# DMA transposes in the retention and the attention of a hybrid encoder block on 8 cores, with paced x loads and split key-value weights

### Which function is being tuned?

```python
h = rmsnorm(x, norm_g)
rq, rk, rv, rg, aq, ak, av, ag, mr, ma = split(h @ w_in)        # 1024 -> 7680 columns
ret = group_norm(retention_fwd(rq, rk, rv) + retention_bwd(rq, rk, rv))   # 4 heads, chunks of 128
y_r = (silu(rg) * ret) @ w_ret_o
aq, ak = rmsnorm_per_head(aq), rmsnorm_per_head(ak)              # 16 query heads, 4 key heads, d = 64
att = window_attention(aq, ak, av, sink)                         # 128-query blocks, 3 key blocks, ALiBi
y_a = (silu(ag) * att) @ w_attn_o
out = x + (sigmoid(mr) * y_r + sigmoid(ma) * y_a) @ w_out
```

### What was edited?

Four things are done.

1. The transposes `kt`, `z`, `tq` and `ta` are taken out of the filler lists; SyncE issues one DMA transpose for each instead, straight from SBUF to SBUF. The ScalarE copies go with them. A buffer that waited for TensorE's transpose (`tn`, `qn`, `att`) now waits for the DMA's landing.
2. The group norm of a chunk is placed after the third filler of its second list, no longer after the last; the gating products become calls of their own.
3. An x load of the state stage waits in addition for the key product of 13 tiles before; ScalarE's squares run ahead by less at the start; the first three own tiles are loaded from inside the state stage.
4. The key-value weights are loaded in eight parts (tiles 40 to 82) instead of one load at tile 24.

```diff
@@ state
+            if t == 91:
+                for q in range(3):
+                    i = row_of(q)
+                    e.dma_start(out=xf[q], in_=x_d[128 * i:128 * (i + 1), :]).then_inc(d_xf[q], 16)
...
             if s >= RX:
                 e.wait_ge(t_j, 8 * ((s - RX) // 8) + 8)
+                e.wait_ge(t_k, s - 12)
...
-            if s == 24:
-                e.dma_start(out=w_kv, in_=win_v[:, :, C_RK:C_RK + 1536]).then_inc(d_wkv, 16)
+            if s >= 40 and s % 6 == 4 and s <= 82:
+                k = (s - 40) // 6
+                e.dma_start(out=w_kv[:, k, :], in_=win_v[:, k, C_RK:C_RK + 1536]).then_inc(d_wkv, 16)
...
-        for s in range(1, LEAD):
-            square(s)
+        square(1)
+        done = 2
...
-            if t + LEAD < NO:
-                square(t + LEAD)
-            elif t + LEAD < NO + 3:
-                own_square(e, t + LEAD - NO)
+            while done < NO + 3 and done <= min(t + LEAD, 2 * t + 2):
+                if done < NO:
+                    square(done)
+                else:
+                    own_square(e, done - NO)
+                done += 1
@@ retention
-            z = [("z", i - 1)] if i else []
-            kt = [("kt", i + 2)] if i + 2 < NOWN else []
             if t == 0:
-                FB[i] = z + kt + qs + g
+                FB[i] = qs + g
             else:
                 FA[i] = g[0:1]
-                FB[i] = g[1:2] + z + g[2:3] + kt + qs + g[3:]
+                FB[i] = g[1:3] + qs + g[3:]
...
+    def sp_ret(e):
+        def keys(n):
+            if n >= 2:
+                e.wait_ge(t_sc, n - 1)
+            e.dma_start_transpose(out=kTr[n % 2], in_=k_tok[:, n, :]).then_inc(d_kt[n % 2], 16)
+
+        e.wait_ge(a_sq2, NI)
+        e.wait_ge(a_p, 29)
+        keys(1)
+        e.wait_ge(a_p, 31)
+        keys(0)
+        for n in range(NOWN):
+            if n + 2 < NOWN:
+                keys(n + 2)
+            e.wait_ge(a_tn, n + 1)
+            e.dma_start_transpose(out=retn(n), in_=tn).then_inc(d_rt[n % 2], 16)
...
         def group_norm(n):
             e.wait_ge(v_nmr, n + 1)
             if n >= 1:
-                e.wait_ge(t_z, n)
+                retn_there(e, n - 1)
...
-            for g in FB[i]:
+            for j, g in enumerate(FB[i]):
                 if g[0] == "ro":
                     act_ret_out(e, g[1], banks[r_bank(g)])
                 else:
                     act_ret_filler(e, g)
-            group_norm(i)
+                if j == 2:
+                    group_norm(i)
+            if len(FB[i]) < 3:
+                group_norm(i)
@@ attention
-                F[s + 1].append(("ta", n - 1))
-                if n + 1 < NOWN:
-                    F[s + 1].append(("tq", n + 1))
...
-    PRO = [("q", 0), ("ag", 0), ("q", 1), ("ag", 1), ("q", 2), ("tq", 0), ("ag", 2), ("q", 3), ("ag", 3), ("tq", 1)]
-    EPI = [("ta", NOWN - 1)] + branch_order(3)
+    PRO = [("q", 0), ("ag", 0), ("q", 1), ("ag", 1), ("q", 2), ("ag", 2), ("q", 3), ("ag", 3)]
+    EPI = branch_order(3)
...
             if s % 6 == 0:
-                e.wait_ge(a_qt, n + 1)
+                queries_there(e, n)
...
             if c == 0 and n:
-                e.wait_ge(t_ta, n)
+                att_there(e, n - 1)
...
+    def sp_att(e):
+        def queries(n):
+            e.wait_ge(v_qn, 2 * n + 2)
...
+            e.dma_start_transpose(out=qTb[n % 2].rearrange("p c g t -> p (c g) t"), in_=qn).then_inc(d_qt[n % 2], 16)
+
+        def attention(n):
+            e.wait_ge(v_att, 2 * n + 2)
+            if n and n % 4 == 0:
+                e.wait_ge(v_g, 2 * n)
+            e.dma_start_transpose(out=attT[:, :, 128 * (n % 4):128 * (n % 4 + 1)], in_=att).then_inc(d_ta[n % 2], 16)
+
+        queries(0)
+        queries(1)
+        for n in range(NOWN):
+            if n:
+                attention(n - 1)
+                if n + 1 < NOWN:
+                    queries(n + 1)
+        attention(LAST)
...
             if i >= 2:
-                e.wait_ge(t_qt, i // 2)
+                queries_there(e, i // 2 - 1)
```

More of the change, by code:

```diff
@@ L246, in own_normalise, with row_of, hT_of @@
                                op0=ALU.mult, op1=ALU.mult).then_inc(v_hn, 1)
+    def row_of(q):
+        return NT - 1 if q == 0 else NOWN if q == 1 else 17 - q
+    def hT_of(q):
+        return hT_halo[:, :, 0:128] if q == 0 else hT_halo[:, :, 128:256] if q == 1 else hT_tile(17 - q)
     def sp_state(e):
@@ L253, in sp_state @@
         e.dma_start(out=oblk, in_=const_d[:, cidx["oblk"] * 128:(cidx["oblk"] + 1) * 128]).then_inc(d_oblk, 16)
+        e.wait_ge(v_w, 1)
         for t in range(XT0, NO, 2):
+            if t == 91:
+                for q in range(3):
+                    i = row_of(q)
+                    e.dma_start(out=xf[q], in_=x_d[128 * i:128 * (i + 1), :]).then_inc(d_xf[q], 16)
             m = (t - XT0) // 2
@@ L460, in build @@
     PS_BKV = [6, 7]
[L462 to L466, removed]
     def sp_own(e):
[L469 to L472, removed]
+        for q in range(3, NI):
+            e.wait_ge(v_hn, q - 2)
             i = row_of(q)
@@ L638, in bwd_kv @@
             o.then_inc(t_bkv, 1)
-        e.wait_ge(d_wkv, 16)
+        e.wait_ge(d_wkv, 128)
         e.wait_ge(v_kp, NO)
@@ L683, in build @@
     d_wro = sem("d_wro")
-    t_kq, a_kq, t_q, a_q, v_q = sem("t_kq"), sem("a_kq"), sem("t_q"), sem("a_q"), sem("v_q")
+    d_kt, d_rt = [sem("d_kt%d" % j) for j in range(2)], [sem("d_rt%d" % j) for j in range(2)]
+    t_q, a_q, v_q = sem("t_q"), sem("a_q"), sem("v_q")
     a_pf, p_kf, t_kv, t_sc, v_su, v_at = sem("a_pf"), sem("p_kf"), sem("t_kv"), sem("t_sc"), sem("v_su"), sem("v_at")
     t_o, v_st, v_mv, v_rsin, p_rs, v_nmr = sem("t_o"), sem("v_st"), sem("v_mv"), sem("v_rsin"), sem("p_rs"), sem("v_nmr")
-    a_tn, t_z, a_z = sem("a_tn"), sem("t_z"), sem("a_z")
+    a_tn = sem("a_tn")
     t_rg, a_rg, v_rg, v_gr, p_gr = sem("t_rg"), sem("a_rg"), sem("v_rg"), sem("v_gr"), sem("p_gr")
@@ L715, in ret_fillers @@
                 qs = [("qp", i + 3)]
-            z = [("z", i - 1)] if i else []
-            kt = [("kt", i + 2)] if i + 2 < NOWN else []
             if t == 0:
-                FB[i] = z + kt + qs + g
+                FB[i] = qs + g
             else:
                 FA[i] = g[0:1]
-                FB[i] = g[1:2] + z + g[2:3] + kt + qs + g[3:]
+                FB[i] = g[1:3] + qs + g[3:]
         return FA, FB
     FA, FB = ret_fillers()
-    RPRO = [("kt", 1), ("qp", 0), ("qp", 1), ("kt", 0)]
-    r_order = RPRO + [g for i in range(NOWN) for g in FA[i] + FB[i]] + [("z", LAST)]
+    RPRO = [("qp", 0), ("qp", 1)]
+    r_order = RPRO + [g for i in range(NOWN) for g in FA[i] + FB[i]]
     r_place = {g: u for u, g in enumerate(r_order)}
@@ L731, in r_bank, with keys_there, retn_there @@
         return PS_R[r_place[g] % 4]
-    def r_seq(kind, i):
-        return (1 - i if i < 2 else i) if kind == "kt" else i
+    def keys_there(e, n):
+        e.wait_ge(d_kt[n % 2], 16 * (n // 2 + 1))
+    def retn_there(e, n):
+        e.wait_ge(d_rt[n % 2], 16 * (n // 2 + 1))
     def r_free(e, g):
@@ L749, in r_read @@
         kind, i = g
[L750 to L754, removed]
+        if kind == "qp":
             e.wait_ge(v_q, i + 1)
@@ L780, in scores @@
         def scores(n):
-            e.wait_ge(a_kq, r_seq("kt", n) + 1 if n else 2)
+            keys_there(e, n)
             e.wait_ge(a_q, 2 * (n // 2) + 2)
@@ L965, in dve_ret_filler, with dve_gated @@
                                    op1=ALU.mult).then_inc(v_rg, 1)
[L966 to L972, removed]
+    def dve_gated(e, b):
+        retn_there(e, 4 * b + 2)
+        retn_there(e, 4 * b + 3)
+        e.wait_ge(v_rg, 8 * b + 8)
+        for m in range(4):
+            e.tensor_tensor(out=gated(b, m), in0=gated(b, m), in1=uR[m].rearrange("p (n t) -> p n t", n=4),
+                            op=ALU.mult).then_inc(v_gr, 1)
     def dve_ret(e):
@@ L1029, in dve_ret @@
             statistics(i)
-            for g in FB[i][0:3]:
+            if i and i % 4 == 0:
+                dve_gated(e, i // 4 - 1)
+            for g in FB[i][0:2]:
                 dve_ret_filler(e, g)
             shift(i)
-            for g in FB[i][3:]:
+            for g in FB[i][2:]:
                 dve_ret_filler(e, g)
@@ L1069, in pool_ret @@
                 e.dma_start(out=w_akv, in_=win_v[:, :, C_AK:C_AK + 512]).then_inc(d_wakv, 16)
-                e.wait_ge(t_kq, NOWN)
+                keys_there(e, NOWN - 2)
+                keys_there(e, NOWN - 1)
                 e.dma_start(out=w_aq, in_=win_v[:, :, C_AQ:C_AQ + 1024]).then_inc(d_waq, 16)
     def pool_gated(e, b):
-        e.wait_ge(a_z, 4 * b + 4)
+        retn_there(e, 4 * b + 2)
+        retn_there(e, 4 * b + 3)
         e.wait_ge(v_rg, 8 * b + 8)
@@ L1126, in build @@
                                          sem("v_att"))
[L1127 to L1130, removed]
+    t_qp, a_qr, p_sq, v_ssa, v_msa, p_rsa, v_qn = (
```

(43 more changed lines are left out.)

### What does the profiler show before the change?

How to read it: one execution, slowest core, us unless ns; L and a number is a source line. 1 busy time by engine, 2 the same in 40 slices (tenths; PEclk the granted TensorE clock), 3 DMA queues, 4 the chain that set the end, 5 groups by cost and what they waited for, 6 DMA issues and landing times.

```text
span 1282.6 us, 22420 instructions; the slowest of 8 cores (1277.1 to 1282.6 us)
## 1 busy us (share of the span) xinstructions
PE 1168.0 (91%) x7072; PEld 592.1 (46%) x7196; DVE 724.2 (56%) x1512; ACT 608.2 (47%) x932; POOL 301.6 (24%) x331
## 2 busy tenths in 40 slices
PE   1999999999999989988889899987889899989998
PEld 0554444444444444446555544433434444444443
DVE  4455555555555756656746634544566575566333
ACT  4754444444444257645555554434654555555200
POOL 3211111111100013221313214222235344243110
PEclk9999999999999989999999999998999999999999
DMA  9996776677775118214000096400120000003167
GB/s 162 144 155 94 105 115 99 100 107 105 110 115 100 49 51 164 66 23 61 2 1 1 3 140 101 66 1 1 24 43 2 1 2 1 1 1 67 66 207 252
DMA packets 83650, 93.37 MB, mean 73 GB/s; under 512 B 49872, under 2 KB 53200, under 8 KB 83536
## 3 DMA queue, kind: packets, MB, share of 16 engines
q0 software_dynamic: 29008, 52.50, 27.5%
q1 hardware_dynamic: 54528, 39.43, 12.5%
HBM read 124.48 MB, written 8.39 MB: 104 GB/s over the span
## 4 chain that ended last, share of the span: by engine, by line
PE 79%; issue 6%; ACT 6%; DVE 5%; POOL 2%; DMA 2%; DVEq 0%; ACTq 0%; POOLq 0%
PE ps_all L447 15%; PE ps_all L430 14%; PE ps_all L623 5%; PE ps_all L1213 4%; PE ps_all L1694 4%; PE ps_all L1404 4%; PE ps_all L1430 4%; PE ps_all L1439 4%; PE ps_all L875 4%; PE ps_all L861 3%; PE ps_all L1421 3%; PE ps_all L419 2%; PE ps_all L1249 2%; PE ps_all L853 2%; ACT arena L920 2%
## 5 line engine op out<-in xcount | busy, mean ns | idle before, releaser
L447 PE MATMUL ps_all<-arena 128*128 128x512 bf16 x872 | 211.2, 381 | 7.6 <-ACT arena L306 6.4
L430 PE MATMUL ps_all<-arena 128*128 128x512 bf16 x873 | 208.2, 379 | 1.2
L372 DVE TENSOR_TENSOR arena<-ps_all,arena 128x512 bf16<-128x512 f32 x112 | 77.5, 692 | 171.3 <-PE ps_all L447 169.5
L306 ACT ACTIVATE arena<-ps_all 128x1024 bf16<-128x1024 bf16 x68 | 69.6, 1024 | 199.7 <-PE ps_all L419 198.9
L447 PEld LDWEIGHTS ps_all<-arena 128*128 128x128 bf16 x896 | 87.6, 98 | 111.2 <-issue 8.3
L267 POOL DMA_DIRECT2D arena<-x x112 | 59.8, 536 | 315.5 <-PE ps_all L430 230.8
L430 PEld LDWEIGHTS ps_all<-arena 128*128 128x128 bf16 x896 | 85.1, 98 | 91.3 <-issue 0.3
L285 ACT ACTIVATE arena<-arena 128x1024 bf16<-128x1024 bf16 x112 | 117.9, 1053 | 9.6 <-DMA arena<-x 5.7
L1462 ACT ACTIVATE arena<-ps_all 128x1024 bf16<-128x1024 f32 x96 | 97.7, 1022 | 28.4 <-PE ps_all L1375 28.3
L623 PE MATMUL ps_all<-arena 128*128 128x512 bf16 x374 | 89.3, 388 | 3.6 <-ACT arena L479 3.1
L384 DVE SCALAR_TENSOR_TENSOR arena<-ps_all,arena 128x512 f32<-128x512 f32 x112 | 83.4, 745 | 0.0
(11 more groups left out here) (166 smaller groups left out, 1793.6 us busy)
## 6 DMA issues: line engine op xcount, KB each, us to landing
arena<-x POOLq DMA_DIRECT2D x112, 256.0 KB, 10.0
arena<-x SPq DMA_DIRECT2D x34, 512.0 KB, 5.5
arena<-w_in POOLq DMA_DIRECT2D x4, 2048.0 KB, 16.7
out<-arena SPq DMA_DIRECT2D x16, 512.0 KB, 3.8
arena<-w_in POOLq DMA_DIRECT2D x3, 1024.0 KB, 14.6
arena<-w_in POOLq DMA_DIRECT2D x1, 3072.0 KB, 26.0
arena<-w_in POOLq DMA_DIRECT2D x8, 256.0 KB, 11.4
arena<-w_ret_o POOLq DMA_DIRECT2D x1, 2048.0 KB, 19.7
```

The costliest lines, as they stand in the source:

```text
L430: o = e.matmul(banks[PS_J[u % 3]], lhsT=xr[s % RX][:, 128 * b:128 * (b + 1)], rhs=kp[s % RK], start=(j == 0), stop=(j == 7))
L447: o = e.matmul(banks[PS_K[s % 2]], lhsT=xTs[:, k, :], rhs=w_kg[:, k, :], start=(k == 0), stop=(k == 7))
```

### How long did it take before?

| | before |
|---|---|
| time, median of 3 runs | 1284.33 us (1283.77 to 1287.2) |
| time of the profiled execution | 1284.16 us |
| span of its slowest core | 1282.6 us (cores: 1277.1 to 1282.6) |
| TensorE matmul busy | 1168.0 us (91%) |
| VectorE busy | 724.2 us (56%) |
| ScalarE busy | 608.2 us (47%) |
| GpSimd busy | 301.6 us (24%) |
| mean granted TensorE clock | 0.985 |
| TensorE on the chain that ended last | 79% |
| TensorE busy in 50 to 430 us | 378 of 380 us |
| TensorE busy in 569 to 760 us (retention) | 168.85 of 191 us |
| TensorE busy in 830 to 905 us (into the attention) | 61.32 of 75 us |
| TensorE busy in 905 to 1200 us (attention) | 263.93 of 295 us |

### What was predicted before the run?

The prediction took TensorE to bound the kernel (91% busy, 79% of the chain). It summed 25 + 12 + 12 + 4 - 5 = 48 us saved, so 1236 us, range 1220 to 1262.

### Did it help?

About level: a run takes 0.22% more time than it did.

The kernel after takes 1288.01 us (median, 1284.27 to 1307.84) against 1284.95 us of the kernel before in the same runs: ratio 1.0022, 95% interval 1.0014 to 1.003. The 1307.84 us is a slow run, with a lower clock on one die, and the ratio leaves it out, with two of 1443 and 1449 us of the kernel before. The profiled execution's cores span 1272.3 to 1288.4 us, and their mean granted clock is 0.966 to 0.975 where it was 0.985 to 0.991.

What follows compares the result with a forecast made beforehand.

Steps and rivals of the forecast that it cites:

- 25 us from the transposes' place in TensorE's list: TensorE's list: removing 48 groups of eight transposes at 0.45 us and 16 half groups at 0.22 saves 25 us.
- 12 from the retention's output waits: Retention: outputs waited 16.1 us for ScalarE's group norm; placed earlier with two copies fewer ahead, 12 us come back.
- 12 from waits in the attention: Attention: query transposes, output transposes and query projections waited 22 us together; 12 us come back, the qn chain stays.
- 4 at the start: Start: the first key product waited 6.4 us for a copy behind five squares; 4 us come back.
- 5 for the landings of DMA transposes: First keys, first queries, each stage's last chunk and the single qn buffer: unhidden landings cost about 5 us together.
- the way to the other side that the prediction named: Single tn, qn and att buffers: every landing delays the norm 5 us a chunk, 80 us, about 1315; slower had 0.07.

### Why the prediction of 1236 us was wrong

The prediction said: 25 us from the transposes' place in TensorE's list, 12 from the retention's output waits, 12 from waits in the attention, 4 at the start, less 5 for the landings of DMA transposes. The kernel after took 1288.01 us, against 1284.95 before.

**The main cause.** The failed step is "most landings are hidden ... should cost about 5 us together". At five places a DMA transpose was in flight beside 2 to 3 MB of weights that were being loaded and landed within 2.5 us of that load, 13 to 20 us after its issue instead of 2.5 to 3.3, and TensorE stood still there for 3.8, 7.8, 11.5, 13.3 and 6.7 us: 43.1 us. With these loads cut to a block each, all transposes as in the change, the kernel took 1237.56 us; the same cut in the kernel before left it at 1285.42 us. So the meeting of transposes and loads cost 50 us, ten times the 5 that the sum had. With the loads cut, the attention was 19.2 us shorter, where it had waited 20.0, and the short stage before it 12.2, where it had waited 11.5 and 2.5 more for weights; but the retention was 19.4 us shorter, where it had waited 11.6. That fits the clock, whose mean in the retention was 0.93 and with the loads cut 0.98, as TensorE was at half its clock after the idle stretches; how much of the rest is the clock was not tested by itself.

The row that should have warned was read and then averaged away: in the state stage transposes took 3.0 to 15.7 us. The sum charged 5 us for all of them together, and the way to the other side that the prediction named (1315 us) charged the median of 5.0 a chunk, but what TensorE paid for were the few long ones. What decides is which loads are in flight when the transpose is issued, and GpSimd's weight loads stand in the code at fixed chunks, so the five meetings could have been listed ahead of the result.

How the two share the DMA engines is seen in the packets: about 1056 for one transpose, 1040 for the 2 MB load beside it, and both landed at 945 us; from 936 to 944 us 669 packets of the transpose's queue went with 646 of the load's. The Trainium skill, page "DMA: Bandwidth & Descriptors", section "Queues, rings and completion order", says that each DMA engine takes turns between its queues packet by packet. By that, two queues with as many packets each end together, which is what the trace has. No run changed the number of packets by itself. That the whole loads in flight set the landing was tested: with three of them in eight parts each, spread over chunks or steps, the same bytes in all, the waits for queries fell from 20.0 to 2.2 us and the kernel took 1265.5 us.

**What held.** With the loads out of the way, the retention shrank from the 192.3 us of the kernel before to 172.9 us, where the sum had 11 us for its transposes and 12 for its waits, and the attention from 374.4 to 349.3 us, where it had 14 and 12. So the gain was there and was given back. That 1237.56 us lies so near the 1236 of the sum is partly luck: TensorE's waits in the attention fell by 11.8 us (41.3 to 29.5) against the 12 counted, but those in the retention by 6.4 us (21.6 to 15.2) against 12, and that was made up by the 5 us set down for landings, of which without the loads a wait of 1.4 us was left.

**The rival that the prediction named** (each landing holds up the single buffers, 1315 us) was wrong as a cost of every chunk: with the same buffers and no loads beside them the kernel took 1237.56 us. At one place it did act: the last group norm of the retention waited for the `tn` buffer while a transpose was in flight beside a load for 19.8 us.

**The start, 4 us.** The first key product did come 6.3 us earlier (23.4 us instead of 29.7), but TensorE then stopped for 3.4 us at the third, for VectorE's scaling of the first keys. VectorE was clearing its sums (16 memsets) until 30.6 us and computed the weights for the scaling only then, though the four squares that they need were done at 26.2 us. In the kernel before it cleared until 30.4 us too, but no key product had come early enough to wait for it:

```profile
21.90 8.59 DVE L347 MEMSET arena<- 128x512 f32 x16
22.13 8.59 DVE L362 MEMSET arena<- 128x512 f32 x16
```

(The first line is of the kernel before, the second of the kernel after.) By 50 us only 0.6 us were left. With the state stage's part of the change alone, put into the kernel before, the ratio was 1.002 (0.9999 to 1.0041). The step failed because one wait was removed without asking which came next.

**The group norm, 12 us.** The prediction credited its new place and the two copies fewer together. The place alone, with transposes still on TensorE, made the kernel slower: 1292.37 us, ratio 1.0055. The output wait fell from 16.1 to 2.5 us, but the key-value products then waited 11.8 us for VectorE and the scores 7.3 us (2.5 before) for ScalarE's copies, which now stood behind the norm. With those copies gone, in the kernel after with and without its loads, 6.6 to 7.8 us of the output wait are left. The old place of the norm with the copies gone was not run.

### What carries over to other kernels?

Before work is moved from an engine to a DMA, list every large load that can be in flight when the small transfer is issued: the price is the landing beside that load (here 13 to 20 us), not the median. Spread the loads, or issue them where nothing waits for a small transfer; three loads in parts, with the same bytes, gave 22 us here. And look at the longest wait, not the sum of work taken away: 54 us of ScalarE and 17 us of TensorE went, and the time did not fall.

### What did the runs show of the hardware?

- A DMA transpose of 128 x 1024 bf16 from SBUF to SBUF landed in 3.0 to 3.3 us for the most part, and in 16.8 us beside a 2 MB load that was issued 1.5 us earlier on another queue. It moved about 1056 packets, and while both were in flight the two queues got through nearly as many packets each (669 and 646 from 936 to 944 us), not as many bytes (0.17 and 1.31 MB).
- Weight loads of 1 to 2 MB that nothing waited for cost nothing: the kernel before took 1285.42 us with them cut to one block each and 1285.43 us with them whole.
- A wait of 13.3 us on TensorE was followed by half the clock: a mean granted clock of 0.50 from 946 to 957.5 us, and the group of eight matmuls behind it took 3.60 us instead of 1.90.
